# Value taps behind the inversion, a later weight split, and half of the first squares summed on VectorE, in a hybrid DeltaNet and attention block

## The chip, the cores and the metric

One Trainium2 chip, all 8 of its cores, one program on all of them. Every core gets its own frame of tokens (its own 128 tokens at the end of 1024 places, the earlier ones ahead of them) and all weights; the cores don't talk to each other. The metric is the device time in microseconds (us) of the slowest core. Engines: TensorE (PE) multiplies, VectorE (DVE) and ScalarE (ACT) work on rows, GpSimd (POOL) helps, SyncE (SP) issues transfers.

## The reference

For x of 1024 tokens x 1024, with 8 heads of 128 in either branch:

```
n = rmsnorm(x, norm1);  [dn q k v | dn a b | dn gate | sb q k v | merge gates] = n @ W_in
A: q, k, v = silu(causal_conv4(.)); q, k = l2norm(.); g = -exp(A_log) softplus(a + dt); beta = sigmoid(b)
   per chunk: L = strict_lower(k_beta k^T * decay);  u, w = (I + L)^-1 [v_beta | k_beta exp(g)]
   v_new = u - w S;  o = (q exp(g)) S + a_qk v_new;  S = S exp(g_last) + (k exp(g_last - g))^T v_new
   o_dn = rmsnorm(o) * silu(gate)
B: A[t,s] = sigmoid(z[t,s]) prod_{s<j<t} (1 - sigmoid(z[t,j])), z = q k^T / sqrt(128);  o_sb = A v
x = x + (sigmoid(gA) (o_dn P_A) + sigmoid(gB) (o_sb P_B)) W_out
x = x + W_down( silu(conv3(n2 W_up)_gate) * conv3(n2 W_up)_up ),  n2 = rmsnorm(x, norm2);  out = rmsnorm(x, norm_f)
```

## The kernel before

**Tiling.** Everything is held transposed, features on the 128 partitions and tokens along a row, in float32. The normed input is kept as a high and a low part (n1_hi, n1_lo), and so is each frame weight unit (w_hi made by `split_hi` on ACT, w_lo by `split_lo` on POOL, both from w_raw, with two buffers each). A product of a unit's block is three matmuls of 512 columns at L366, a "part"; a unit has 16 parts, two halves of 8.

**Slots.** Each head runs through 44 slots. In every slot each engine's program holds, one behind the other, what belongs to it: the delta rule of head h, the attention of head h, the early work for head h+1, and one or two parts of projection. `PARTS_IN_SLOT` spreads the parts; units per head are DN_K, DN_V, SB_V and, in the first eight slots of the next round, SB_K. DN_Q, DN_G and SB_Q are needed for the own tokens only (`own_products`, L331). A first pass of 44 slots ahead of the loop makes the keys and values of head 0; in it the input is normed too.

**The early work for a head** (`pe_early`, `act_early`, `vec_early`). At TURN_SLOT 31 the keys are transposed and squared (L610), the logarithm follows (L615), at slots 35 and 36 DVE makes decay rows (L747) and PE spreads them (L498), at 36 and 37 DVE and ACT form the decays (L769, L618), at 38 PE multiplies keys by keys (L525), and at 39 and 40 DVE makes the lower triangle (L778).

**The inversion.** `triangle_to_rows` on SP sends the triangle's 16x16 blocks to DRAM in eight transfers (L730) and fetches them back with one block per partition (L733). DVE inverts them in slots 2 to 4 of the head's own round (`vec_solve`), and `inverse_to_columns` (L738, L743) brings them back the same way. Only behind them, in slot 4, does DVE read the first half of SB_K out of its bank (nsk, L423), and PE needs this bank for DN_K in slot 8. From slot 12 on PE combines the blocks level by level (L567, L570, L576), and from slot 18 on the chunks follow. The values' last taps are in slot 0 of the round (L344, `TAP_SLOTS` with SLOTS = 44), their SiLU in slot 3, their transposes in slot 7 (L493).

**SP's order** for a round: load DN_K and DN_V of a head, its three own units (`load_own`, L278), the triangle of the head before, SB_V, the inverse of the head before, SB_K. `load_unit` (L273) waits until the unit two ahead has been split in both parts, so a split's slot decides when the load behind it is issued. The split of SB_K stands one slot behind the values' last part (`splits_at`, slot 33), and the load of the next head's DN_V waits for it.

**The last head** has no projections to run beside it. PE's filler there are the 16 merge gates, 128 blocks spread by `gate_steps` from slot 9 on. The program is in two blocks, and all engines meet between slots 8 and 9 of this head; the inverse is sent behind this meeting. A gate's weights lie in a ring of five.

**The first pass.** For the norm, ACT and POOL square x by pieces of 128x512, PE sums them with a matrix of ones (`sum_squares`, L1157), ACT takes roots, PE turns them, DVE inverts them (L1328) and PE spreads them (`token_factors`). The decay inputs a and b are 32 more columns, in eight groups between value parts (`between`), read by DVE (L1374), transposed (L1213) and turned into decays.

Of the kernel before, what the change touches and what calls it, by code (L numbers as in the profile page):

```python
# [14 lines left out]
P = 128  # L15
# [43 lines left out]
def projection_parts():  # L59
# [3 lines left out]
    def frame(u):  # L63
# [12 lines left out]
ROWS_SLOT = 36  # L76
Q_TURN_SLOT = 38
V_TURN_SLOT = 7
# [18 lines left out]
def delta_steps():  # L97
    pe = ["gq", "v0", "v1", "qk"]
    act = ["ck", "kd0", "kd1", "eg", "eT", "vb0", "vb1"]
    dve = ["T", "at", "cq"]  # L100
    pool = [f"C{level}" for level in range(FIRST_LEVEL, LEVELS)]
    for level in range(FIRST_LEVEL, LEVELS):
        pe += [f"P{level}", f"X{level}", f"Y{level}"]
        act += [f"P{level}", f"K{level}"]
        dve += [f"X{level}", f"Y{level}"]
# [33 lines left out]
def build(nc, x_t, norm1, w_frame, w_own, w_ab, conv, a_log, dt_bias, dn_norm, w_tail, norm2,  # L139
# [17 lines left out]
    with whole:  # L157
# [101 lines left out]
        def own_unit(h, u):  # L259
            return OWN_UNITS * h + u  # L260
# [51 lines left out]
        def splits_at(h, t):  # L312

            made = []
            for u in range(BIG_UNITS):
# [3 lines left out]
                if t == HALF_DONE[u, 1] + 1 and U < BIG_UNITS * HEADS:  # L319
                    made.append(U)  # L320
# [54 lines left out]
        def act_silus(act, h, t):  # L375
# [4 lines left out]
            if t == QG_SILU:  # L380
                act.wait_ge(q_taps, DN_TAPS * (h + 1))
                act.activation(nq[:, O0:2 * P], nq[:, O0:2 * P], ACT.Silu).then_inc(silus, 1)
                act.wait_ge(own_read, own_unit(h, DN_G) + 1)
# [149 lines left out]
        def pe_delta(pe, h, t):  # L533
# [6 lines left out]
            if t == V_TURN_SLOT:  # L540
                pe.wait_ge(silus, step(h, SILUS, "v1"))
                for i in (0, 1):
                    pe.wait_ge(delta_act, step(h, D_ACT, f"kd{i}"))
                    turn(i, side_bank[i], nv, delta_products)
            if t == 8:
                pe.wait_ge(early_act, step(h, E_ACT, "sqq"))
                for n, cols in OWN_COLS.items():
                    mm = pe.matmul(dbank[0][:, 2 * P + cols.start:2 * P + cols.stop], ck[:, chunk(n)], nq[:, cols],
                                   start=True, stop=True)
                mm.then_inc(delta_products, 1)  # L550
            level, part = level_at(t)
# [54 lines left out]
        def act_early(act, h, t):  # L606
# [6 lines left out]
            if t == TURN_SLOT + 3:  # L613
# [20 lines left out]
        def act_delta(act, h, t):  # L634
# [20 lines left out]
            if t == V_TURN_SLOT:  # L655
                for i in (0, 1):
                    act.wait_ge(delta_products, step(h, D_PE, f"v{i}"))
                    for q in range(4):
                        n = 4 * i + q
                        last = out(vb[:, chunk(n)], side_bank[i][:, chunk(q)], scale=col(BETA, n))  # L660
                    last.then_inc(delta_act, 1)
            level, part = level_at(t)
            if part == 0:
# [8 lines left out]
                out(there, kept).then_inc(delta_act, 1)  # L672
            n, part = chunk_at(t)
# [1104 lines left out]
```

## Time and profile before

| | |
|---|---|
| median of 3 runs | 881.94 us (877.36 to 882.86) |
| the profiled execution | 878.53 us |
| its span on the slowest core | 876.7 us (cores 869.9 to 876.7) |
| PE, PE weight loads | 822.3 us (94%), 697.9 us (80%) |
| DVE, ACT, POOL | 518.5 us (59%), 383.0 us (44%), 217.6 us (25%) |
| DMA | 93.92 MB, mean 107 GB/s |

The span is the time from the first to the last instruction of a core; what the execution takes beyond it lies before and after. A time at the head of a row is counted from the span's start. The value in brackets behind a row is the engine's idle time just before it and what ended it. Line numbers are those of the kernel before.

### The profile page before, as it was taken

What the parts mean: (1) busy time and instruction counts of PE and PEld (TensorE: products, weight loads), DVE (VectorE), ACT (ScalarE), POOL (GpSimd) and SP (SyncE); (2) the same over time, 40 slices, a digit from 0 to 9 for tenths busy, and PEclk for the clock granted to TensorE, in tenths of its full rate; (3) what the DMA queues carried; (4) which work ended last, traced back from release to release, by engine and by line L of the source; (5) the groups of instructions that cost most, each with busy time, mean ns of one, the idle gap of its engine ahead of it and who ended that gap; (6) DMA issues with size and microseconds to landing.
All of it is one profiled execution on the core that took longest, in us unless ns stands there. A gap on an engine that the chain in (4) does not pass through costs nothing. (4 is left out here: it accounts for less than half of the span.)

```text
span 876.7 us, 14176 instructions; the slowest of 8 cores (869.9 to 876.7 us)
## 1 busy us (share of the span) xinstructions
PE 822.3 (94%) x5408; PEld 697.9 (80%) x5408; DVE 518.5 (59%) x1126; ACT 383.0 (44%) x879; POOL 217.6 (25%) x182
## 2 busy tenths in 40 slices
PE   5878899999999999999999999999997999999997
PEld 3547688877887887788788778878886999999996
DVE  6343746485566648556664855666472422498886
ACT  6316533564454356446435644643562320323333
POOL 3611212131131213113121311312110100165654
PEclk9998899999999999999999999999998999999999
DMA  8400410211041021203102210411206829799993
GB/s 247 143 24 1 126 31 25 97 36 50 1 126 31 25 94 37 51 1 110 47 25 81 51 50 1 122 36 30 93 10 192 295 98 285 232 312 326 316 314 114
DMA packets 41554, 93.92 MB, mean 107 GB/s; under 512 B 21776, under 2 KB 24080, under 8 KB 35728
## 3 DMA queue, kind: packets, MB, share of 16 engines
q1 hardware_dynamic: 41488, 93.02, 34.6%
q8 instruction: 43, 0.70, 0.3%
q14 instruction: 23, 0.19, 0.1%
HBM read 91.43 MB, written 1.57 MB: 106 GB/s over the span
## 5 line engine op out<-in xcount | busy, mean ns | idle before, releaser
L366 PE MATMUL psum<-n_hi,w_hi 128*128 128x512 f32 x512 | 228.0, 445 | 18.9 <-DVE n_lo L1322 10.5
L366 PE MATMUL psum<-n_hi,w_lo 128*128 128x512 f32 x512 | 203.1, 397 | 0.0
L366 PE MATMUL psum<-n_lo,w_hi 128*128 128x512 f32 x512 | 202.9, 396 | 0.0
L290 POOL TENSOR_TENSOR w_lo<-w_raw,w_hi 128x1024 fp32r<-128x1024 f32 x31 | 75.2, 2426 | 256.0 <-ACT w_hi L284 238.6
L366 PEld LDWEIGHTS psum<-n_hi,w_hi 128*128 128x128 f32 x512 | 98.2, 192 | 38.5 <-issue 24.1
L366 PEld LDWEIGHTS psum<-n_hi,w_lo 128*128 128x128 f32 x512 | 97.4, 190 | 22.6
L366 PEld LDWEIGHTS psum<-n_lo,w_hi 128*128 128x128 f32 x512 | 98.5, 192 | 14.3 <-issue 2.6
L1542 PEld LDWEIGHTS psum<-scratch,ring 128*128 128x128 f32 x704 | 81.8, 190 | 2.0 <-issue 0.5
L1542 PE MATMUL psum<-scratch,ring 128*128 128x130 f32 x704 | 82.3, 275 | 0.3 <-DVE scratch L1688 0.3
L331 PE MATMUL psum<-n_own,wo 128*128 128x130 f32 (+1 forms) x544 | 71.1, 284 | 0.8 <-PEq L1038 0.8
L331 PEld LDWEIGHTS psum<-n_own,wo 128*128 128x128 f32 x544 | 67.4, 198 | 1.3 <-DVE nsk L423 0.9
L1692 DVE SCALAR_TENSOR_TENSOR scratch<-scratch,taps 128x128 f32<-128x128 f32 x88 | 64.1, 728 | 3.4 <-DVE scratch L1688 0.3
L636 ACT ACTIVATE vnew<-psum 128x128 f32<-128x128 f32 x64 | 18.2, 284 | 94.6 <-PE psum L587 94.5
L828 DVE COPY scratch<-psum 128x512 f32<-128x512 f32 x24 | 16.6, 692 | 69.7 <-PE psum L570 69.7
L837 DVE SCALAR_TENSOR_TENSOR rr<-psum,tab,scratch 128x128 f32<-128x128 f32 x56 | 19.5, 349 | 61.8 <-PE psum L581 61.8
L1529 POOL TENSOR_TENSOR w_lo<-ring,w_hi 128x1024 fp32r<-128x1024 f32 x15 | 36.2, 2414 | 76.1 <-ACT w_hi L1627 76.1
L636 ACT ACTIVATE R<-psum 64x256 f32<-64x256 f32 x48 | 18.2, 380 | 78.3 <-PE psum L567 78.0
L875 POOL TENSOR_TENSOR scratch<-scratch,level_mask 128x512 f32<-128x512 f32 x24 | 31.6, 1333 | 69.0 <-PE psum L567 58.7
L344 DVE SCALAR_TENSOR_TENSOR nv<-pre,cwt,nv 128x512 f32<-128x512 f32 x48 | 45.4, 945 | 1.1
L842 DVE SCALAR_TENSOR_TENSOR S<-S,tab,psum 128x128 f32<-128x128 f32 x48 | 16.5, 343 | 47.7 <-PE psum L599 47.7
L344 DVE SCALAR_TENSOR_TENSOR nk<-pre,cwt,nk 128x512 f32<-128x512 f32 x48 | 44.0, 917 | 0.4
L636 ACT ACTIVATE scratch<-psum,tab 128x128 f32<-128x128 f32 x128 | 34.7, 381 | 11.4 <-PE psum L493 11.4
(265 smaller groups left out, 1471.5 us busy)
## 6 DMA issues: line engine op xcount, KB each, us to landing
ring<-w_tail SPq DMA_DIRECT2D x45, 1024.0 KB, 7.3
wo<-w_own SPq DMA_DIRECT2D x34, 512.0 KB, 7.0
w_raw<-w_frame SPq DMA_DIRECT2D x32, 512.0 KB, 3.9
scratch<-x_t SPq DMA_DIRECT2D x16, 256.0 KB, 8.7
w_raw<-w_own SPq DMA_DIRECT2D x6, 512.0 KB, 6.6
blocks_out<-scratch SPq DMA_DIRECT2D x64, 8.0 KB, 1.5
scratch<-blocks_in SPq DMA_DIRECT2D x64, 8.0 KB, 2.0
x_own<-x_t SPq DMA_DIRECT2D x1, 520.0 KB, 13.9
```

The costliest lines, as they stand in the source:

```text
L290: pool.tensor_tensor(w_lo[U % 2][:, :, :], w_raw[U % 2][:, :, :], w_hi[U % 2][:, :, :].bitcast(F32), ALU.subtract).then_inc(lo_split, 1)
L331: mm = pe.matmul(own_bank(O, width), weights[:, k, :], act_rows[:, k, QOWN - width:QOWN], start=(k == 0), stop=(k == KB - 1))
L344: v.scalar_tensor_tensor(out=y, in0=x, scalar=w[:, DN_TAPS - 1 - j:DN_TAPS - j], in1=y, op0=ALU.mult, op1=ALU.add).then_inc(taps, 1)
L366: mm = pe.matmul(gemm_bank[half], w[U % 2][:, k, :], a[:, k, halves(half)], start=(k == 0 and j == 0), stop=(k == KB - 1 and j == 2))
L636: return act.activation(dst, src, func, **kw)
L828: v.tensor_copy(X[:, 0:T // 2], dbank[1]).then_inc(delta_vec, 1)
L837: v.scalar_tensor_tensor(out=rr[:, :], in0=dbank[1][:, chunk(0)], scalar=col(NBEG, n), in1=vb[:, chunk(n)], op0=ALU.mult, op1=ALU.add).the ...
L842: v.scalar_tensor_tensor(out=S[:, :], in0=S[:, :], scalar=col(EGLAST, n), in1=dbank[1][:, chunk(2)], op0=ALU.mult, op1=ALU.add).then_inc(d ...
L875: pool.tensor_tensor(Cs[level % 2][:, 0:T // 2].rearrange("p (n b s) -> p n b s", n=TB, b=nb), dec.rearrange("p (n b r s) -> p n b r s", n ...
L1529: pool.tensor_tensor(d_lo[f % DOWN_RING][:, :, :], landed(pool, down_unit(f)), d_hi[f % DOWN_RING][:, :, :].bitcast(F32), ALU.subtract).th ...
L1542: mm = pe.matmul(tail_bank(q)[:, 0:OWN], w[:, k, :], src[:, k, :], start=(k == 0), stop=(k == KB - 1))
L1692: v.scalar_tensor_tensor(out=cv[i], in0=upre[i][:, HALO - j:OWN - j], scalar=w[:, 2 - j:3 - j], in1=cv[i], op0=ALU.mult, op1=ALU.add).then ...
```

## The change

Seven edits, made together.

1. *Values.* The second half's last two taps go from slot 0 to slots 5 and 6, the SiLU from slot 3 to 8, the two transposes with their scaled copies from slot 7 to 13 and 15, between the levels.
2. *Splits.* The split of SB_K goes from slot 33 to 38. The logarithm of the key sums goes from slot 34 to 33.
3. *Queries.* Their last taps and SiLU come a few slots sooner.
4. *First pass, keys.* All early work of head 0 is done four slots sooner.
5. *First pass, squares.* The second half's eight square pieces are added up by DVE, seven adds of 128x512, and PE sums them in one product instead of eight.
6. *First pass, decay inputs.* Four groups of eight products instead of eight groups of four; reads in slots 18 and 19, transposes at 20 instead of 23, sums at 26 instead of 31.
7. *Last head.* 40 of the 128 gate blocks are spread over slots 9 to 11, where 14 stood, the other 88 over the slots from 12 on.

```diff
+FIRST_EARLIER = 4
-V_TURN_SLOT = 7
+V_TURN_SLOTS = (13, 15)
-             (DN_V, 0): (30, 34, 42, 43), (DN_V, 1): (33, 43, SLOTS, SLOTS)}
-Q_TAPS = (25, 28, 30, 30)
+             (DN_V, 0): (30, 34, 42, 43), (DN_V, 1): (33, 43, SLOTS + 5, SLOTS + 6)}
+Q_TAPS = (25, 27, 27, 28)
-K_SILU, QG_SILU, V_SILU = 28, 31, 3
+K_SILU, G_SILU, V_SILU = 28, 31, 8
+SPLIT_SLOTS = {DN_V: 38}
...
-                if t == HALF_DONE[u, 1] + 1 and U < BIG_UNITS * HEADS:
+                if t == SPLIT_SLOTS.get(u, HALF_DONE[u, 1] + 1) and U < BIG_UNITS * HEADS:
...
-            if t == TURN_SLOT + 3:
+            if t == TURN_SLOT + 2:
                 act.wait_ge(early_act, step(h, E_ACT, "sqk"))
...
-            AB_TURN = HALF_DONE[DN_V, 0] + 2
-            SUMS_SLOT = AB_TURN + 8
+            AB_PARTS, AB_READ, AB_TURN, SUMS_SLOT = 4, (18, 19), 20, 26
...
+                    def sum_added():
+
+                        pe.wait_ge(x_added, KB - 1)
+                        pe.matmul(dbank[1], ones[:, :], squares(0), start=True, stop=True).then_inc(x_ss, 1)
...
-                        pe_early(pe, 0, t)
+                        pe_early(pe, 0, t + FIRST_EARLIER)
...
+                    def add_squares(k):
+                        v.wait_ge(x_sq_pool if k % 2 else x_sq_act, KB // 2 + k // 2 + 1)
...
+                        v.tensor_tensor(squares(0), squares(0), squares(k), ALU.add).then_inc(x_added, 1)
                     for i in range(2 * KB):
                         low_part(i // KB, i % KB)
-                        if i == FACTORS_AFTER:
-                            factors(0)
+                        if KB + 2 <= i:
+                            add_squares(i - KB - 1)
+                    add_squares(KB - 1)
+                    factors(0)
...
+            STEPS_AHEAD = 5 * KB
...
-                steps, slots = GATES * KB, MERGE_SLOT - LAST_SLOTS
+                steps, ahead, slots = GATES * KB, LEVEL_SLOT - LAST_SLOTS, MERGE_SLOT - LEVEL_SLOT
+                def made(u):
+                    if u <= LEVEL_SLOT:
+                        return max(0, STEPS_AHEAD * (u - LAST_SLOTS) // ahead)
+                    return min(steps, STEPS_AHEAD + (steps - STEPS_AHEAD) * (u - LEVEL_SLOT) // slots)
```

What the numbers do to the order shows in three places. First ACT, in the round of a middle head, from the squares of the key sums to those of the queries. Before:

```order
L610 ACTIVATE scratch,sums<-psum 128x128 x7
L284 ACTIVATE w_hi<-w_raw 128x1024 [waits gemm_halves,raw_landed1]
L636 ACTIVATE vnew<-psum 128x128 [waits delta_products]
L615 ACT_TABLE_LOAD
L615 ACTIVATE logs<-sums,eps 128x8 [waits early_act]
L636 ACTIVATE vnew<-psum 128x128 [waits delta_products]
L618 ACT_TABLE_LOAD
L618 ACTIVATE scratch<-scratch 128x1024 [waits early_vec]
L620 ACTIVATE inv<-logs 128x8 [waits early_act]
```

The same place now:

```order
L619 ACTIVATE scratch,sums<-psum 128x128 x7
L624 ACT_TABLE_LOAD
L624 ACTIVATE logs<-sums,eps 128x8 [waits early_act]
L645 ACTIVATE vnew<-psum 128x128 [waits delta_products] x2
L627 ACT_TABLE_LOAD
L627 ACTIVATE scratch<-scratch 128x1024 [waits early_vec]
L629 ACTIVATE inv<-logs 128x8 [waits early_act]
L289 ACTIVATE w_hi<-w_raw 128x1024 [waits gemm_halves,raw_landed1]
```

The split (w_hi) stood ahead of the logarithm and two chunk copies (vnew); now it stands behind both, behind the exponential of the decays and behind inv. SP's order is unchanged: the load that waits for this split still stands ahead of the triangle's transfers.

Second DVE, at the start of a head's round; decT are the own tokens' decays, the L787 row is the first of the inversion. Before, the two last taps (nv, x2) ahead of them:

```order
L344 SCALAR_TENSOR_TENSOR nv<-pre,cwt,nv 128x512 [waits conv_taps,gemm_read]
L747 SCALAR_TENSOR_TENSOR rows<-logs,tab 128x2 [waits early_act]
L344 SCALAR_TENSOR_TENSOR nv<-pre,cwt,nv 128x512 [waits conv_taps] x2
L815 SCALAR_TENSOR_TENSOR decT<-psum,rows,neg_mask 128x2 [waits delta_act]
L815 SCALAR_TENSOR_TENSOR decT<-psum,rows,neg_mask 128x128
L787 TENSOR_SCALAR scratch<-scratch 64x8 [waits early_pool,triangle_back]
```

The end of the inversion now:

```order
L725 TENSOR_REDUCE scratch<-scratch 64x64 [waits early_vec]
L716 TENSOR_TENSOR scratch<-scratch 64x512 [waits early_vec]
L730 TENSOR_REDUCE scratch<-scratch 64x8x8 [waits early_vec]
L431 TENSOR_TENSOR nsk<-psum,rstd_rows 128x512 [waits gemm_halves]
L349 SCALAR_TENSOR_TENSOR nv<-pre,cwt,nv 128x512 [waits conv_taps] x2
L431 TENSOR_TENSOR nsk<-psum,rstd_rows 128x512 [waits gemm_halves]
```

The two taps moved behind the whole inversion and behind the first read of SB_K, and stand ahead of the second.

Third PE in the last head, between the meeting of the engines and the first level (L567, now L576), with one row for some blocks of a gate. Before:

```order
L331 MATMUL psum<-n_own,wo 128x130 [waits own_read,own_landed0,gemm_read]
L331 MATMUL psum<-n_own,wo 128x130 x3
L893 MATMUL psum<-identf,nsv 128x128 [waits early_vec,gemm_read]
L893 MATMUL psum<-identf,nsv 128x128 x7
L331 MATMUL psum<-n_own,wo 128x130 x4
L331 MATMUL psum<-n_own,wo 128x130 [waits own_read,own_landed1]
L331 MATMUL psum<-n_own,wo 128x130 x5
L567 MATMUL psum<-scratch 64x64 [waits inverse_back,delta_vec,delta_pool,delta_act]
```

Now, from the transposes of the attention's values (nsv) on:

```order
L902 MATMUL psum<-identf,nsv 128x128 x7
L336 MATMUL psum<-n_own,wo 128x130 x3
L336 MATMUL psum<-n_own,wo 128x130 [waits own_read,own_landed2]
L336 MATMUL psum<-n_own,wo 128x130 x7
L336 MATMUL psum<-n_own,w_raw 128x130 [waits own_read,gate_in0]
L336 MATMUL psum<-n_own,w_raw 128x130 x7
L336 MATMUL psum<-n_own,w_raw 128x130 [waits own_read,gate_in1]
L336 MATMUL psum<-n_own,w_raw 128x130 x7
L576 MATMUL psum<-scratch 64x64 [waits inverse_back,delta_vec,delta_pool,delta_act]
L576 MATMUL psum<-scratch 64x64 x7
L579 MATMUL psum<-identf,scratch 128x128 x4
L336 MATMUL psum<-n_own,wo 128x130 [waits own_read,own_landed0]
```

Five gates (with thirteen blocks ahead of these rows) now stand ahead of the first level, and the sixth begins right behind it.

## Rows read from the trace of the kernel before

**Rows 1.** The page's PE line, and what PE waited for in total, times, longest.

```profile
PE 822.3 (94%) x5408; PEld 697.9 (80%) x5408; DVE 518.5 (59%) x1126; ACT 383.0 (44%) x879; POOL 217.6 (25%) x182
...
PE psum L498 <- DVE rows L747: 12.1, 9, 3.8
...
PE psum L366 <- DVE nsk L423: 4.6, 6, 0.8
```

**Rows 2.** Timeline of PE in a middle head: start, us, engine, what, [idle before].

```profile
474.02 1.09 PE L498 MATMUL psum<-identf,rows 128*128 128x128 f32 x8 [0.67 <-DVE rows L747]
...
496.93 1.09 PE L493 MATMUL psum<-identf,nv 128*128 128x128 f32 x8 [0.23 <-ACT nv L390]
...
500.61 0.47 PE L366 MATMUL psum<-n_hi,w_hi 128*128 128x512 f32 x1 [0.75 <-DVE nsk L423]
...
507.38 0.69 PE L567 MATMUL psum<-scratch 128*64 128x64 f32 x16 [0.16 <-issue]
```

**Rows 3.** Timeline of ACT in the same stretch.

```profile
470.38 1.11 ACT L284 ACTIVATE w_hi<-w_raw 128x1024 fp32r<-128x1024 f32 x1
...
479.30 0.19 ACT L620 ACTIVATE inv<-logs 128x8 f32<-128x8 f32 x1
```

**Rows 4.** Timeline of POOL in the same stretch.

```profile
471.56 2.38 POOL L290 TENSOR_TENSOR w_lo<-w_raw,w_hi 128x1024 fp32r<-128x1024 f32 x1 [0.48 <-ACT w_hi L284]
```

**Rows 5.** Timeline of DVE: one row of the first pass, two of the middle head.

```profile
29.64 2.29 DVE L1322 SCALAR_TENSOR_TENSOR n_lo<-scratch,ck,n_hi 128x512 fp32r<-128x512 f32 x1 [2.90 <-ACT n_hi L1239]
...
473.29 0.74 DVE L747 SCALAR_TENSOR_TENSOR rows<-logs,tab 128x8 f32<-128x8 f32 x2 [0.49 <-ACT logs L615]
...
493.98 0.15 DVE L787 TENSOR_SCALAR scratch<-scratch 64x8 f32<-64x8 f32 x1
```

**Rows 6.** Timeline of SP's queue in the middle head: time of issue.

```profile
474.01 0.33 SPq L273 DMA_DIRECT2D w_raw<-w_frame  x1
...
484.18 3.64 SPq L730 DMA_DIRECT2D blocks_out<-scratch  x8
```

**Rows 7.** DMA issues by line, KB each, median us to landing: start, then 470 to 500.

```profile
ck<-dt_bias SPq DMA_DIRECT2D x1, 4.0 KB, 9.3
...
wo<-w_own SPq DMA_DIRECT2D x3, 512.0 KB, 7.6
...
blocks_out<-scratch SPq DMA_DIRECT2D x8, 8.0 KB, 1.5
...
scratch<-blocks_out SPq DMA_DIRECT2D x1, 64.0 KB, 2.5
```

**Rows 8.** Busy us of each engine in two stretches; the last two numbers are DMA.

```profile
476.00:483.00 7.00, 7.00 (x48) 6.19 (x47) 2.48 (x10) 3.05 (x6) 0.00 (x0) 1.00 0.91 296
483.00:484.00 1.00, 1.00 (x7) 0.83 (x6) 1.00 (x5) 0.46 (x4) 0.00 (x0) 1.00 0.06 21
```

**Rows 9.** The same view behind a long wait; third number from the end is PE's clock.

```profile
87.70:91.70 4.00, 4.00 (x15) 3.54 (x16) 2.18 (x9) 1.12 (x2) 0.00 (x0) 0.57 0.51 133
```

**Rows 10.** Timeline of PE in the first pass and first round.

```profile
17.59 1.02 PE L1157 MATMUL psum<-nsk,ones 128*128 128x512 f32 x2
...
39.03 0.47 PE L366 MATMUL psum<-n_hi,w_hi 128*128 128x512 f32 x1 [2.57 <-DVE pre L423]
...
103.83 0.43 PE L498 MATMUL psum<-identf,rows 128*128 128x128 f32 x2 [3.85 <-DVE rows L747]
...
116.58 0.48 PE L366 MATMUL psum<-n_hi,w_hi 128*128 128x512 f32 x1
```

**Rows 11.** Timeline of the last head: SP's queue and PE.

```profile
653.46 0.46 SPq L738 DMA_DIRECT2D blocks_in<-scratch  x1
655.49 2.40 PE L331 MATMUL psum<-n_own,wo 128*128 128x130 f32 x20
...
662.33 5.30 SPq L310 DMA_DIRECT2D wo<-w_own  x2
664.24 1.12 PE L567 MATMUL psum<-scratch 128*64 128x64 f32 x16 [6.35 <-DMA scratch<-blocks_in]
```

More of the change, by code:

```diff
@@ L539, in pe_delta @@
                 as_rows(dbank[1], rows[:, 0, :], (TB - 2, TB - 1), delta_products)
[L540 to L544, printed above, removed]
             if t == 8:
                 pe.wait_ge(early_act, step(h, E_ACT, "sqq"))
+                pe.wait_ge(delta_act, step(h, D_ACT, "ck"))
                 for n, cols in OWN_COLS.items():
@@ L550, in pe_delta @@
                 mm.then_inc(delta_products, 1)
+            for i in (0, 1):
+                if t == V_TURN_SLOTS[i]:
+                    pe.wait_ge(silus, step(h, SILUS, "v1"))
+                    pe.wait_ge(delta_act, step(h, D_ACT, f"kd{i}"))
+                    turn(i, side_bank[i], nv, delta_products)
             level, part = level_at(t)
@@ L672, in act_delta @@
                 out(there, kept).then_inc(delta_act, 1)
+            for i in (0, 1):
+                if t == V_TURN_SLOTS[i]:
+                    act.wait_ge(delta_products, step(h, D_PE, f"v{i}"))
+                    for q in range(4):
+                        n = 4 * i + q
+                        last = out(vb[:, chunk(n)], side_bank[i][:, chunk(q)], scale=col(BETA, n))
+                    last.then_inc(delta_act, 1)
             n, part = chunk_at(t)
@@ L1172, in token_factors @@
                         tr.then_inc(x_rows, 1)
-                    SUMS_AFTER = {i: [i - SUMS_LAG] for i in range(SUMS_LAG, 2 * KB + SUMS_LAG)}
                     def between(u, i):
@@ L1183, in between @@
                             return
-                        for n in SUMS_AFTER.get(j, []):
-                            sum_squares(n // KB, n % KB)
-                        for half in (0, 1):
-                            if j == KB * (half + 1) + SUMS_LAG + 2:
+                        if 0 <= j - SUMS_LAG < KB:
+                            sum_squares(0, j - SUMS_LAG)
+                        if j == 2 * KB:
+                            sum_added()
+                        for half, first in ((0, KB + SUMS_LAG + 1), (1, 2 * KB + 2)):
+                            if j == first:
                                 std_columns(half)
-                            if j == KB * (half + 1) + SUMS_LAG + 4:
+                            if j == first + 2:
                                 token_factors(half)
-                        if u != DN_V or i >= KB:
+                        if u != DN_V or i >= AB_PARTS:
                             return
@@ L1194, in between @@
                             pe.wait_ge(tab_dve, TAB_DVE["wlow"])
-                        for piece in (2 * i, 2 * i + 1):
+                        for piece in range(2 * KB // AB_PARTS * i, 2 * KB // AB_PARTS * (i + 1)):
                             half, k = piece // KB, piece % KB
@@ L1464, in build @@
             MERGE_SLOT = HALO_SLOT + 13
+            STEPS_AHEAD = 5 * KB
             def gate_steps(t):
-                steps, slots = GATES * KB, MERGE_SLOT - LAST_SLOTS
-                first, last = (max(0, min(steps, steps * (u - LAST_SLOTS) // slots)) for u in (t, t + 1))
+                steps, ahead, slots = GATES * KB, LEVEL_SLOT - LAST_SLOTS, MERGE_SLOT - LEVEL_SLOT
[3 more added lines that the diff above has]
+                    return min(steps, STEPS_AHEAD + (steps - STEPS_AHEAD) * (u - LEVEL_SLOT) // slots)
+                first, last = made(t), made(t + 1)
                 blocks_k = [divmod(i, KB) for i in range(first, last)]
```

50 lines of the change are left out of this document (27 added, 23 removed).

## The prediction

> **What bounds the kernel now.** Three views, in this order. The page's busy shares and the list of what TensorE (PE) waited for: PE is busy 822.3 of 876.7 us, and its idle time stands in a few repeated waits [rows 1]. So a microsecond counts here only if PE works or waits through it. Then the timeline of one middle head, to see which chain ends each of these waits [rows 2 to 6]. Then the SyncE (SP) queue and its transfers, since the chain that brings the inverse back runs through DRAM [rows 6 to 8]. The profiled execution took 878.53 us, 1.8 more than its span; it lies 3.4 below the median, 881.94.
>
> In a middle head PE waits four times: 0.67 us for the decay rows at 474.02, 0.23 for the values' SiLU at 496.93, 0.75 at 500.61 before the key projection can reuse its bank (VectorE, DVE, reads nsk only after the inversion), and 0.16 for the inverse at 507.38 [rows 2]. The first wait ends with DVE's rows at 473.29, which end as GpSimd's (POOL's) w_lo split 471.56 + 2.38 = 473.94 ends; that split follows ScalarE's (ACT's) w_hi split at 470.38 [rows 3 to 5]. The third ends 6.63 us after the inversion starts (493.98 to 500.61) [rows 2, 5].
>
> **What the change does in the middle heads.** The split of slot 33 goes to slot 38, and the logarithm goes a slot ahead. The wait of 0.67 falls away, because neither split is left ahead of the rows. With the last two value taps behind the inversion and the values' transposes at slots 13 and 15, the 0.23 falls away too. Their PE work (0.8 of the 1.09 us listed at 496.93, as the next products overlap it) only moves.
>
> But SP's queue is in program order. Behind the split wait stand one value weight load (474.01) and three own loads, and behind these the eight transfers of the triangle (484.18), which the inversion needs [rows 6]. So each queue entry moves with the split. How late? ACT can take the new split only after the slot-37 exponentials (inv at 479.30 + 0.19, so 479.4 with overlap, less 0.67 for PE's earlier arrival: 478.7). From w_hi start to the load took 474.01 - 470.38 = 3.63 us [rows 3, 6]. The load then issues at 482.4, where it was 474.01. The four loads move 2 MB: the DMA share is 0.91 from 476 to 483 and 0.06 afterwards, so they end 9.0 us after the first issue [rows 8], in the new kernel at 491.4. Before, they were gone 1.1 us ahead of the triangle. Now the triangle is ready at 483.5 with all of them in front.
>
> Do small transfers overtake? The nearest row says no: at the start a 4 KB load issued behind several MB took 9.3 us to land, where the 8 KB transfers of the triangle take 1.5 [rows 7]. I take the row at its word: one queue, served in turn. The Trainium skill says the same in "DMA: Bandwidth & Descriptors", section "Queues, rings and completion order": descriptors of one issuing engine are consumed in ring order on each DMA engine. By that rule this change costs time, by its opposite it gains; the 9.3 us agree with the rule.
>
> So the triangle lands at 491.4 + 1.3 (own transfer and landing, from the 1.5 of a free queue; bounds 0.7 to 2) = 492.7, its way back takes 2.5 [rows 7], the inversion starts at 495.2 (493.98 before), and PE gets its bank at 495.2 + 6.63 = 501.8. PE arrives at 500.61 - 0.75 - 0.67 - 0.23 - 0.8 = 498.16. It waits 3.7 us instead of 0.75. The wait for the inverse stays about as it is, since both sides move by the same amount. Long waits also cost clock: after PE's wait of some 3.5 us that ended at 87.70 the granted clock was 0.57 over 4 us [rows 9], the lower level, 1.2 GHz, for most of them, which is 4 x 0.43 = 1.7 us lost. I take 1.8 with a little behind the window (bounds 0 to 2.5). Per middle head: 3.7 + 1.8 - (0.67 + 0.23 + 0.75) = +3.85. There are six (the bank wait stands six times in [rows 1], and the bulk loads stand ahead of the triangles of heads 1 to 6): **+23.1 us**. If the queue were no obstacle, the decay exponential, not the taps, would start the inversion at about 492.65, the bank wait would be 1.2 and each head would gain 0.45.
>
> **First head.** Seven sums of squares of 512 columns leave PE: 1.02 us is listed for one (17.59 [rows 10]), some 0.86 net of what overlaps it. Five lie ahead of the key's last block. The adds that replace them (about 0.65 us each on DVE, by estimate below the 0.75 to 1.5 that its three-operand passes of 512 columns take; a gain on DVE is excluded, since they are new work) are covered by DVE's idle time except the last two, which stand behind n_lo at 29.64, itself held to 31.93 [rows 5]. PE therefore waits some 2.7 us for the factors and starts the values 2.4 us sooner than at 39.03 [rows 10]. The decay inputs in four parts let PE reach its transposes with three value blocks fewer done, while DVE's chain behind the second factors keeps its length: an estimated 3 us net there. Keys four slots ahead, without POOL's split beside the row steps, leave the wait for the first rows about as long, ahead of less work, and remove that of 3.85 at 103.83 [rows 10]. I estimate 97 instead of 103.83 for the next decay rows, and 1.8 less clock loss. That would be 8.7. It is given back at the same place as above: the triangle of head 0 is ready four slots sooner, but stands behind the same four loads, which wait for the split of slot 38. By the same arithmetic (logarithm of the query sums at 89.7, load at 93.3, loads gone at 102.3, inversion 106.3) the bank comes at 113, PE arrives at 107.3, and with the moved transposes and the clock it is 115.6 against 116.58, where that key product starts now [rows 10]. Sum for the first head: **-1 us** (bounds -9 and +5).
>
> **Last head.** No bulk but two loads stand ahead of its triangle; the inversion starts as before. The value taps and SiLU now end the first program block (all engines meet there), 1.45 us later: two taps of 0.75. The inverse was sent right behind that meeting, at 653.46, and PE waited 6.35 us for it until 664.24 [rows 11]. In the new kernel PE has 40 gate blocks instead of 14 to do there, 0.224 us each (ten of them are the 20 rows at 655.49, with an overlap at the end [rows 11]): with the transposes 0.9 + 9.0 us from 655.1, and a slow-clock loss of 1.8, it is at 666.7, when the inverse (665.7) is there. So +2.4; then 26 blocks fewer behind, -5.8; the values' transposes, +0.8; no clock loss after the wait, -1.8; and the sixth gate's weights, issued right behind the inverse (662.33 before [rows 11], so 663.8) with some 5 us to land, about 1 us late, +1.0. With the 0.67 of this head's rows: **-4 us** (bounds -6 and +2).
>
> **Sum.** 876.7 - 1 + 23.1 - 4 = 894.8 us span, 896.6 with the 1.8 around it, against 878.53 for the profiled execution: 1.021 of it. On the median that ratio gives 900; I forecast 898, between the two.
>
> **Rivals.**
> - The queue lets the small transfers through (faster; it decides at this point: if the triangle lands by about 490.6 instead of 492.7, where PE's wait is 1.6 us and costs no clock,, a middle head is at its old length). For it: the loads are spread over 16 DMA engines, which also work at a share below 1. Against it: the 4 KB load of 9.3 us. Time: first head -5, middle heads 6 x -0.45 = -2.7, last head -4: 878.5 - 11.7 = 867.
> - The queue holds them, but PE's waits cost no clock. For it: the waits of 0.7 in the middle heads cost none, and nothing between 0.8 and 2.5 was seen there. Against it: 3.7 lies closest to the wait ahead of [rows 9], not to the short ones that cost nothing. Seven losses of 1.8 less: 897 - 12.6 = 884; on the median 886. Loads that drain 2 us faster come to the same region.
> - A new bound in the last head: the gate's weights arrive with four ring loads of 1 MB behind one another (their landing was not measured in such a burst), or the meeting of the engines moves more: up to +8, 905 or more.
> - The change does nothing measurable: gains of the first and last head equal the stalls. That needs middle heads of +1; the triangle would have to land near 491.5 and the waits cost no clock.
>
> **How the numbers follow.** The forecast 0.55 (its own range 889 to 905), the clock rival 0.15, the faster rival 0.2, no effect 0.05, worse than 905 0.05. A change of this kernel under 1% can't be told from none; that is 873 to 891. Faster by over 1%: the faster rival, 0.2. Within 1%: the clock rival, most of it, and no effect, 0.17. Slower: 0.63. The range reaches down to the middle of the faster rival, whose lower half and the worst case it leaves out: 867 to 905.
>
> **What would show it.** Right: PE's largest repeated wait is the one for nsk, 3 to 4.5 us in six or seven heads, with DVE waiting for a transfer ahead of the inversion; the triangle's way out lands 8 us and more after its first issue; the granted clock dips once per head; the waits for rows are gone. Wrong: triangle transfers that land in 1.5 us beside running loads; nsk waits of 1 us; or a split that issues its loads well ahead of 482 in the frame used here.

## The result, and the profile after

The changed kernel takes 902.24 us (median of 4 runs, 895.67 to 908.77), the kernel before 882.13 in the same measurement: a ratio of 1.024, interval 1.015 to 1.033. It is slower. The profiled execution took 895.67 us, its span on the slowest core, core 0, is 893.9 us. The first four kernels under The experiments ran on a chip where the clock of some or all cores was lowered for long stretches, the kernel before included, so of them only the lengths of the heads 3 to 6 are compared, which were free of it.

The page's PE line of the changed kernel, answering to [rows 1]:

```profile
PE 825.2 (92%) x5394; PEld 703.0 (79%) x5394; DVE 503.8 (56%) x1133; ACT 386.2 (43%) x881; POOL 216.8 (24%) x182
```

What PE waited for on core 0: total, times, longest.

```profile
PE psum L371 <- DVE nsk L431: 30.3, 7, 6.4
...
PE psum L506 <- DVE rows L756: 3.7, 1, 3.7
PE psum L336 <- PEq L1046: 3.0, 1, 3.0
PE psum L336 <- DMA wo<-w_own: 2.4, 1, 2.4
```

L371 is the projection (L366 before), L506 the decay rows (L498 before), L336 the own products and gates. The wait for nsk was 4.6 us in six heads, and is 30.3 in seven; the waits for rows shrank from nine to one. These two lines alone tell where the time went, and what was gained.

SP's queue in a middle head (issue times), and DVE and PE there:

```profile
416.11 0.33 SPq L278 DMA_DIRECT2D w_raw<-w_frame  x1
416.49 1.40 SPq L283 DMA_DIRECT2D wo<-w_own  x3
417.93 4.11 SPq L739 DMA_DIRECT2D blocks_out<-scratch  x8
427.23 0.46 SPq L742 DMA_DIRECT2D scratch<-blocks_out  x1
```

```profile
429.34 0.17 DVE L796 TENSOR_SCALAR scratch<-scratch 64x8 f32<-64x8 f32 x1 [2.94 <-DMA scratch<-blocks_out]
```

```profile
435.93 0.76 PE L371 MATMUL psum<-n_hi,w_hi 128*128 128x512 f32 x1 [4.29 <-DVE nsk L431]
```

The four loads now stand right ahead of the triangle's eight transfers [rows 6]. The fetch, which waits until all eight have landed, is issued 9.3 us after the first of them; before it was 5.1 us, from 484.18 [rows 6] to this row of the same queue:

```profile
489.24 0.46 SPq L733 DMA_DIRECT2D scratch<-blocks_out  x1
```

DVE then waits for the fetch in each of the seven heads (1.5 to 5.3 us), which it never did before, and PE waits 4.29 us for the bank. The transfers' median landing, 1.5 us in [rows 7], is in the changed kernel:

```profile
blocks_out<-scratch SPq DMA_DIRECT2D x64, 8.0 KB, 5.3
```

Whether the bytes ahead are really what holds them can be read from the packets that moved in single microseconds (queue: packets, MB, share of the 16 DMA engines), 422 to 423:

```profile
q1 hardware_dynamic: 117, 0.41, 101.5%
```

and 423 to 424:

```profile
q1 hardware_dynamic: 849, 0.28, 109.9%
```

From 419 to 423 there are 103 to 117 packets per us, nearly 4 KB each on the average; the small ones of the triangle come in a burst, in a us of 849 packets, only when the loads are running out. Behind the wait the clock drops; busy us of the engines from 435.93 to 441.93, with PE's granted clock as the third number from the end:

```profile
435.93:441.93 6.00, 6.00 (x21) 4.85 (x22) 2.26 (x5) 1.85 (x3) 2.37 (x1) 0.59 0.16 22
```

That is 6 x 0.41 = 2.5 us lost, where the six us behind the wait of 0.75 before were at clock 1.00:

```profile
500.61:506.61 6.00, 6.00 (x31) 5.04 (x32) 2.77 (x3) 1.22 (x3) 2.41 (x1) 1.00 0.17 23
```

To compare heads I use the start of the first level (L567 before, L576 now), and the first product of the final merge (L1542, L1577). Before, slowest core:

```profile
123.14 0.69 PE L567 MATMUL psum<-scratch 128*64 128x64 f32 x16
...
584.22 0.69 PE L567 MATMUL psum<-scratch 128*64 128x64 f32 x16 [0.25 <-DMA scratch<-blocks_in]
...
708.90 1.13 PE L1542 MATMUL psum<-o_sb,ring 128*128 128x130 f32 x8 [0.69 <-issue]
```

After, slowest core (684.85 is the first level of the last head):

```profile
121.27 0.69 PE L576 MATMUL psum<-scratch 128*64 128x64 f32 x16
...
602.68 0.69 PE L576 MATMUL psum<-scratch 128*64 128x64 f32 x16
...
684.85 0.69 PE L576 MATMUL psum<-scratch 128*64 128x64 f32 x16
...
725.38 1.13 PE L1577 MATMUL psum<-o_sb,ring 128*128 128x130 f32 x8 [0.69 <-issue]
```

| stretch, slowest cores | before | after | difference | predicted |
|---|---|---|---|---|
| to the first level of head 0 | 123.1 | 121.3 | -1.9 | -1 |
| six heads, to the first level of head 6 | 461.1 | 481.4 | +20.3 | +23.1 |
| to the merge | 124.7 | 122.7 | -2.0 | -4 |
| to the end | 167.8 | 168.5 | +0.7 | 0 |
| span | 876.7 | 893.9 | +17.2 | +18.1 |

### The profile page after: what moved, and what is told of

Read it like the earlier page. It is cut to its first block and busy times, and to the rows that moved or that the text cites. A ratio compares the mean times of both kernels' runs of the same rounds, so it can differ in the third digit from the quotient of the medians.

```text
span 893.9 us, 14181 instructions; the slowest of 8 cores (882.9 to 893.9 us)
## 1 busy us (share of the span) xinstructions
PE 825.2 (92%) x5394; PEld 703.0 (79%) x5394; DVE 503.8 (56%) x1133; ACT 386.2 (43%) x881; POOL 216.8 (24%) x182
## 5 line engine op out<-in xcount | busy, mean ns | idle before, releaser
L371 PE MATMUL psum<-n_hi,w_hi 128*128 128x512 f32 x512 | 232.3, 454 | 40.3 <-DVE nsk L431 30.3
L371 PE MATMUL psum<-n_lo,w_hi 128*128 128x512 f32 x512 | 208.1, 406 | 0.0
L371 PE MATMUL psum<-n_hi,w_lo 128*128 128x512 f32 x512 | 207.6, 406 | 0.0
L295 POOL TENSOR_TENSOR w_lo<-w_raw,w_hi 128x1024 fp32r<-128x1024 f32 x31 | 75.7, 2441 | 301.2 <-ACT w_hi L289 287.8
L371 PEld LDWEIGHTS psum<-n_hi,w_hi 128*128 128x128 f32 x512 | 101.3, 198 | 60.3 <-issue 45.7
L371 PEld LDWEIGHTS psum<-n_hi,w_lo 128*128 128x128 f32 x512 | 100.6, 197 | 23.9
L371 PEld LDWEIGHTS psum<-n_lo,w_hi 128*128 128x128 f32 x512 | 101.8, 199 | 14.8 <-issue 1.9
L1577 PEld LDWEIGHTS psum<-scratch,ring 128*128 128x128 f32 x704 | 81.8, 190 | 2.1 <-issue 0.5
L1577 PE MATMUL psum<-scratch,ring 128*128 128x130 f32 x704 | 82.3, 275 | 0.3 <-DVE scratch L1723 0.3
L336 PE MATMUL psum<-n_own,wo 128*128 128x130 f32 (+1 forms) x544 | 69.7, 280 | 5.4 <-PEq L1046 3.0
L336 PEld LDWEIGHTS psum<-n_own,wo 128*128 128x128 f32 x544 | 66.2, 195 | 6.3 <-DVE nsk L431 3.2
L1727 DVE SCALAR_TENSOR_TENSOR scratch<-scratch,taps 128x128 f32<-128x128 f32 x88 | 66.5, 755 | 3.4 <-DVE scratch L1723 0.3
L884 POOL TENSOR_TENSOR scratch<-scratch,level_mask 128x512 f32<-128x512 f32 x24 | 28.9, 1219 | 54.1 <-PE psum L576 52.8
L997 POOL TENSOR_TENSOR scratch<-scratch 128x511 f32<-128x511 f32 (+1 forms) x16 | 19.5, 1221 | 79.5 <-DVE scratch L977 55.5
```

Of the source, the lines that this page charges most:

```text
L295: pool.tensor_tensor(w_lo[U % 2][:, :, :], w_raw[U % 2][:, :, :], w_hi[U % 2][:, :, :].bitcast(F32), ALU.subtract).then_inc(lo_split, 1)
L336: mm = pe.matmul(own_bank(O, width), weights[:, k, :], act_rows[:, k, QOWN - width:QOWN], start=(k == 0), stop=(k == KB - 1))
L371: mm = pe.matmul(gemm_bank[half], w[U % 2][:, k, :], a[:, k, halves(half)], start=(k == 0 and j == 0), stop=(k == KB - 1 and j == 2))
L884: pool.tensor_tensor(Cs[level % 2][:, 0:T // 2].rearrange("p (n b s) -> p n b s", n=TB, b=nb), dec.rearrange("p (n b r s) -> p n b r s", n ...
L997: pool.tensor_tensor(b[:, first:last], b[:, first:last], k[:, first + 1:last + 1], ALU.mult).then_inc(attn_pool, 1)
L1577: mm = pe.matmul(tail_bank(q)[:, 0:OWN], w[:, k, :], src[:, k, :], start=(k == 0), stop=(k == KB - 1))
```

## The experiments

The table gives medians over the eight cores: the start of the first level in head 0, the distance from one head's first level to the next (heads 3 to 6), and the time from head 6's first level to the merge. The last column, the median landing of the triangle's eight transfers, is that of the slowest core. For the kernels whose names begin with a_ only the columns of a head and of the landing are to be compared. The ratios come from more than one chip, each from a measurement beside the kernel before.

| kernel | ratio to before (interval) | head 0 | a head | last | triangle lands in |
|---|---|---|---|---|---|
| before | 1 | 121.0 | 76.8 | 122.9 | 1.5 |
| changed | 1.024 (1.015 to 1.033) | 120.8 | 79.3 | 122.2 | 5.3 |
| changed, second measurement | 1.024 (1.019 to 1.028) | 120.5 | 79.5 | 122.8 | 5.5 |
| a_split33 | none | 117.1 | 77.3 | 125.5 | 1.6 |
| a_triangle_first | none | 115.7 | 75.9 | 122.9 | 1.5 |
| a_own_behind | 0.982 (0.975 to 0.989) | 115.6 | 76.0 | 122.6 | 1.9 |
| a_act_queue | 1.004 (0.996 to 1.012) | 117.3 | 79.5 | 123.1 | 5.5 |
| b_split38 | 1.011 (1.008 to 1.015) | 119.5 | 78.7 | 120.8 | 4.8 |
| t_own_last | 0.996 (0.994 to 0.998) | 114.8 | 76.2 | 123.3 | 1.6 |
| t_taps_front | 1.003 (1.002 to 1.004) | 117.1 | 78.1 | 123.3 | 1.5 |
| t_gates28 | 0.992 (0.989 to 0.996) | 114.8 | 76.3 | 121.9 | 1.5 |
| t_keys_late | 0.998 (0.996 to 1.000) | 115.7 | 76.1 | 123.5 | 1.5 |
| t_first_before | 1.001 (0.999 to 1.003) | 118.5 | 75.9 | 124.6 | 1.6 |
| t_turn11 | 0.990 (0.988 to 0.993) | 114.1 | 76.1 | 121.2 | 1.5 |

**1. The split back in its slot.**

```diff
-SPLIT_SLOTS = {DN_V: 38}
+SPLIT_SLOTS = {}
```

> The changed kernel with the split of SB_K back in slot 33, all else as changed. Queue theory (four bulk loads stand ahead of the triangle's transfers because their issue waits for the split): the loads are issued some 8 us sooner and are gone when the triangle is ready; its transfers land in 1.5 us (5.3 in the changed kernel), PE's wait for nsk in heads 1 to 6 falls from 4.0 us to 0.5 to 1.5 and costs no clock, a middle head takes 76 to 77 us instead of 80.0, the first head's key product comes near 107. The wait of 0.7 us for rows may be back. Ratio to the kernel before 0.990 (0.985 to 0.995). Rival, the value taps and SiLU behind the inversion are what holds the heads: the wait for nsk stays at 3 to 4 us and the ratio at 1.02.

Its SP queue, on core 3:

```profile
408.67 0.33 SPq L278 DMA_DIRECT2D w_raw<-w_frame  x1
409.05 2.05 SPq L283 DMA_DIRECT2D wo<-w_own  x3
418.83 3.63 SPq L739 DMA_DIRECT2D blocks_out<-scratch  x8
424.83 0.46 SPq L742 DMA_DIRECT2D scratch<-blocks_out  x1
```

```profile
PE psum L506 <- DVE rows L756: 8.6, 8, 2.8
PE psum L371 <- DVE nsk L431: 6.5, 5, 1.3
```

The loads have 10 us for themselves, the triangle lands in 1.6, the wait for nsk is 1.3 and a head takes 77.3 instead of 79.3 us. So the stall follows the split, not the value taps, which are behind the inversion here too. But the head is not below 77, as the rows wait comes back: eight times instead of once, 0.9 in the middle heads. The later split did bring what the prediction gave it, and took more.

**2. The order on SP alone.** The split stays in slot 38; only lines of SP's program move.

```diff
                             load_unit(sp, unit(h, DN_K))
+                            triangle_to_rows(sp, h - 1)
                             load_unit(sp, unit(h, DN_V))
-                            for u in range(OWN_UNITS):
-                                load_own(sp, own_unit(h, u))
-                        if h:
-                            triangle_to_rows(sp, h - 1)
                         load_unit(sp, unit(h, SB_V))
                         if h:
                             inverse_to_columns(sp, h - 1)
+                            for u in range(OWN_UNITS):
+                                load_own(sp, own_unit(h, u))
```

> The changed kernel, split of SB_K still in slot 38, but SP's program has the triangle's nine transfers ahead of the load of DN_V, and the three own loads behind the inverse's transfers. Queue theory: order on SP alone is the cause, so the stall goes although the split stays: triangle lands in 1.5 us, the inversion starts 1.3 us sooner than in the kernel before (its start is then set by the decay exponential), PE's wait for nsk about 1.2 us without clock loss, middle head 76.1 us. Ratio 0.987 (0.982 to 0.993). Rival, it is where the split stands on ACT and POOL: ratio stays 1.015 or more.

```profile
396.96 3.63 SPq L739 DMA_DIRECT2D blocks_out<-scratch  x8
402.88 0.46 SPq L742 DMA_DIRECT2D scratch<-blocks_out  x1
403.44 1.00 SPq L278 DMA_DIRECT2D w_raw<-w_frame  x2
```

(core 3.) The fetch follows 5.9 us after the first transfer instead of 9.3, and a head takes 75.9 us: below the kernel before, with the split as late as in the changed kernel. This is the run that separates the two theories: where the split stands on ACT and POOL costs nothing that a head's length shows, what it holds up in SP's queue costs it 3.4 us.

**3. A smaller dose.** The load of DN_V (0.5 MB) stays ahead of the triangle, the own loads (1.5 MB) go behind the inverse.

```diff
                             load_unit(sp, unit(h, DN_V))
-                            for u in range(OWN_UNITS):
-                                load_own(sp, own_unit(h, u))
-                        if h:
                             triangle_to_rows(sp, h - 1)
                         load_unit(sp, unit(h, SB_V))
                         if h:
                             inverse_to_columns(sp, h - 1)
+                            for u in range(OWN_UNITS):
+                                load_own(sp, own_unit(h, u))
```

> The changed kernel, with the three own loads (1.5 MB) behind the inverse's transfers; the DN_V load (0.5 MB), which waits for the split of slot 38, stays ahead of the triangle. A smaller dose of the same cause. Queue theory: 0.5 MB drains in 9.0 x 0.5/2 = 2.3 us from its issue, inside the 4 us in which SP issues the eight triangle transfers, so the last of them land in 1.5 to 2 us and nothing is left of the stall: ratio 0.988 (0.983 to 0.994), wait for nsk 1 to 1.5 us. If the wait for the split itself (SP standing still until both parts are split) were the cause, and not the bytes behind it, the ratio would stay at 1.015 to 1.02.

Landing 1.9 us, a head 76.0. SP still stands before the triangle until both parts of the split are made. So it is not SP's waiting, but the bytes issued right ahead: 2 MB hold the transfers, 0.5 MB are gone in time.

**4. Another queue.** The same four loads, issued by ACT in slot 40.

```diff
+        def late_loads(act, h, t):
+            if t == 40 and h < HEADS:
+                load_unit(act, unit(h, DN_V))
+                for u in range(OWN_UNITS):
+                    load_own(act, own_unit(h, u))
...
-                            load_unit(sp, unit(h, DN_V))
-                            for u in range(OWN_UNITS):
-                                load_own(sp, own_unit(h, u))
...
+                        late_loads(act, 1, t)
...
+                                late_loads(act, h + 2, t)
```

> The changed kernel, with the DN_V load and the three own loads issued by ACT in slot 40 instead of by SP; the bytes move at nearly the same time (issue some 2 us later) but stand in another queue than the triangle's transfers. If order within one queue is what holds the triangle: it lands in 1.5 to 2.5 us beside the running loads, the wait for nsk is 1 to 2 us, ratio 0.988 (0.983 to 0.995). If the 16 DMA engines being full is what holds it, in whatever queue: the triangle lands in 4 us or more, wait for nsk 3 us or more, ratio 1.01 to 1.02.

Core 0; ACT's queue:

```profile
422.25 0.33 ACTq L278 DMA_DIRECT2D w_raw<-w_frame  x1
422.63 1.42 ACTq L283 DMA_DIRECT2D wo<-w_own  x3
```

SP's:

```profile
423.44 4.03 SPq L745 DMA_DIRECT2D blocks_out<-scratch  x8
432.54 0.46 SPq L748 DMA_DIRECT2D scratch<-blocks_out  x1
```

No load stands ahead of the triangle in its queue now, and it lands as late as in the changed kernel: 5.5 us, the fetch 9.1 us behind the first, a head 79.5. Of the two answers put down, it is that of the full engines. The ratio, 1.004, is below the 1.01 that was expected with it; of this kernel the head's length counts. The packets show how. From 427 to 428 and from 429 to 430, q10 being ACT's queue and q1 SP's:

```profile
q10 hardware_dynamic: 104, 0.39, 94.9%
q1 hardware_dynamic: 96, 0.01, 6.6%
```

```profile
q1 hardware_dynamic: 884, 0.05, 59.6%
q10 hardware_dynamic: 39, 0.10, 27.7%
```

With two queues the engines take about one packet of each in turn: 96 small packets beside 104 of nearly 4 KB. The triangle is cut into about a thousand packets (884 in this one us), so at a hundred per us a queue of its own helps it little until the loads have run out. The same section of the Trainium skill that the prediction names ("DMA: Bandwidth & Descriptors", "Queues, rings and completion order") says that an engine goes round the queues it has work for, packet by packet. The two nearly equal counts agree with that, if a packet of the profile is a packet of this rule, which no run here shows.

The turns are not the whole of it. Issued from 423.44 on, the triangle has none of its packets moving before 426.6, 3.2 us later; over all cores and the heads 1 to 6 it is 3.2 to 5.5 us, and in the kernel before it was 0.8 in this place (485.00 after 484.18). What holds them so long in a queue of their own, no run tells.

**5. The split alone, in the kernel before.** `SPLIT_SLOTS = {DN_V: 38}` and nothing else.

> The kernel before, with only the split of SB_K moved from slot 33 to 38. If that move alone makes the stall: the triangle's transfers land in 5 us or more instead of 1.5, the inversion starts some 1.2 us later (495.2 against 493.98 in the frame of the prediction), the wait for the rows (0.67) goes, PE's wait for nsk is 2 to 3 us instead of 0.75 with some clock lost behind it, a middle head takes 78 to 79.5 us instead of 76.8. Ratio 1.018 (1.008 to 1.028). Rival, the stall needs the moved value taps too: ratio below 1.005.

Slowest core (L367 is the projection):

```profile
PE psum L367 <- DVE nsk L424: 15.1, 5, 5.6
```

Ratio 1.011, a head 78.7 (+1.9): one number makes a head nearly 2 us longer, and the value taps are not needed for it. In the changed kernel a head gets 2.5 to 2.7 longer, most likely since PE comes to the same late bank sooner there. Of the whole loss the ratio shows the number to cause under half by itself (1.1 of 2.4%), as head 0 and the last head are 1.5 and 2.1 us shorter in b_split38 than before.

**6. The own loads later still.** As 2, but the own loads stand behind the load of SB_K.

> The changed kernel with the triangle's transfers ahead of the load of DN_V, and the three own loads behind the load of SB_K, so that nothing large is issued right behind the inverse's eight transfers. In the variant with the own loads right behind the inverse these landed in 2.9 us (2.0 in the kernel before) and PE waited up to 2.3 us at the first level on some cores. Expected: landing back at 2.0, no such wait, middle head 75.8 us on all cores, ratio 0.985 (0.978 to 0.992). Rival: the longer landing comes from the later reading of DN_V or SB_V, and stays.

Ratio 0.996 where 0.985 was expected: 2.8 points below the changed kernel, by the order of SP's program alone, and just faster than before. The inverse lands in 2.5 us on the slowest core (2.0 before on the slowest) and in 1.8 to 3.2 us on the eight, and PE waits for it on every core, from 1.2 us in two heads (core 4, where a head takes 75.7) to 9.8 us in seven (core 7, the slowest, 77.2). The rival holds here: it is not the own loads. Which of the later loads it is stays open.

**7. The taps ahead of the inversion again.** As 6, with slots SLOTS, SLOTS and V_SILU 3.

> As t_own_last, with the values' last two taps back ahead of the inversion (slot 0) and their SiLU in slot 3; the transposes stay at slots 13 and 15. By the prediction's numbers the decay exponential lets the inversion start 1.3 us sooner than two taps do (492.65 against 493.98): so here the wait for nsk goes from 1.3 us to 2 to 2.6, and a middle head from 75.8 us to 76.8 to 78 (the upper end if clock is lost). Ratio 0.008 to 0.015 above t_own_last. If the taps' place does not matter, as the triangle or the decay exponential is what comes last, both are equal.

The wait for nsk in the heads 1 to 6 is 2.0 to 2.1 us instead of 1.3, and a head takes 78.1 instead of 76.2: 0.8 of wait and, behind it, a lower clock. One such wait on core 3 and the six us after it, and another that cost nothing:

```profile
420.97:426.97 6.00, 6.00 (x24) 4.84 (x25) 1.25 (x3) 0.95 (x2) 1.10 (x1) 0.72 0.15 20
499.04:505.04 6.00, 6.00 (x30) 5.04 (x31) 1.23 (x3) 1.09 (x2) 1.08 (x1) 1.00 0.12 19
```

6 x 0.28 = 1.7 us are lost in the first. So moving the taps was worth more than the 0.45 us per head that the prediction gave all edits together without the stall, because it keeps the wait short enough to cost no clock; behind the stalled triangle none of it was to be seen.

**8. Fewer gates ahead of the last head's first level.** As 6, with `STEPS_AHEAD = 28`.

> As t_own_last, with 28 instead of 40 gate blocks ahead of the last head's first level. In the changed kernel PE reached that level with 40 blocks some 3 us after the inverse could be there, and then waited 2.4 us for the sixth gate's weights. With 28: first level 2.5 us sooner, the weights are there when they are needed (12 more blocks stand ahead of them), the blocks themselves only move. Last head 2 to 3 us shorter than in t_own_last on cores that waited there, ratio 0.002 to 0.003 below it. Rival: PE now waits for the inverse instead, nothing gained.

Last head 121.9 instead of 123.3, ratio 0.992 instead of 0.996 (their intervals, 0.989 to 0.996 and 0.994 to 0.998, overlap a little). The wait for the gate's weights, 1.5 to 4.2 us on five of the cores of t_own_last, is left on one.

**9. The first pass.** As 6, with `FIRST_EARLIER = 0`; and as 6, with the first pass wholly as before.

> As t_own_last, with the early work of head 0 in its old slots (edit 4 undone), all else kept. In t_own_last the first level of head 0 is reached at 113 to 117 us, in the kernel before at 120 to 123. The prediction gave most of the first pass's gain to the squares (2.4) and the decay inputs (3), little to the keys themselves. Expected: first level of head 0 at 116 to 118, later heads as in t_own_last, ratio 0.002 to 0.004 above it. Rival: the keys' earlier place is what counts (it also takes the second wait for rows, 3.85 us, away): first level at 120 or later, ratio 0.006 above.

> As t_own_last, with the whole first pass as it was (edits 4, 5 and 6 undone: squares summed by PE, decay inputs in eight groups, keys in their old slots). Expected: first level of head 0 at 120 to 122 us, a mean of 5 to 6 us later than in t_own_last, later heads as there; ratio 0.006 to 0.007 above t_own_last, about 1.002. If the first pass gives nothing once the triangle is free, equal to t_own_last.

Head 0 reaches its first level at 114.8 in t_own_last, 115.7 with the keys late, 118.5 with the old pass. So keys give 0.9, squares and decay inputs 2.8 together; 3.7 where 5 to 6 were expected. Each is a median of eight cores in one execution, and the cores of t_own_last lie between 113.3 and 116.9, so the 0.9 is no more than a hint. The other 2.5 of the 6.2 us ahead of the kernel before come from the edits and the order that remain in t_first_before. In the changed kernel 5.7 of the 6.2 are given back at head 0's triangle (120.5).

**10. The first transposes ahead of the first level.** As 8, with `V_TURN_SLOTS = (11, 13)` and the lists of steps that go with it.

> As t_gates28, with the values' two transposes in slots 11 and 13 instead of 13 and 15: the first stands ahead of the first level again, where PE waited 0.5 to 1.4 us for the inverse on the cores that have the longer landing. Expected: that wait 0.5 us shorter per head, first level otherwise the same, ratio 0.990 to 0.992 (t_gates28: 0.992). Rival: the SiLU or the scaled copies are not ready by slot 11 and PE waits for them: no gain or 0.5 us per head lost.

Ratio 0.990 (0.988 to 0.993), median 869.19 us. PE's waits for the inverse add up to 4.9 us a core, mean of eight, against 6.6 in t_gates28, 0.2 us a head of the 0.5 expected; the heads' length, 76.1 against 76.3, shows hardly a difference, and the intervals of both kernels overlap. What is measured is that this version beats both kernels: by 1.0% the one before, and by 3.3% the changed one (0.990 / 1.024), which ran beside it:

> The changed kernel itself, unchanged, on the same chip as these three, for direct comparison. Expected: ratio to the kernel before 1.018 to 1.026, wait for nsk 3 to 5 us in six or seven heads.

## Why the prediction was right, and where not

It said 898 us and slower; the result is 902.24, the ratio 1.024 where the sum gave 1.021. That the span fits so closely, 893.9 for 894.8, is in part luck: in the table above the first head is 0.9 us and the middle heads are 2.8 us below their terms, the last head is 2.0 and the tail 0.7 above.

*The queue in the middle heads.* Right in its place, and near in its size on the slowest core. On core 0 the wait for nsk in heads 1 to 6 is 5.48, 4.66, 3.43, 4.29, 3.14 and 2.81 us, a mean of 4.0 where 3.7 was worked out. The clock lost in the six us behind them is 1.95 on the average, where 1.8 was taken. From the first load's issue to the fetch of the triangle the prediction had 10.3 us; it is 427.23 - 416.11 = 11.1. Over all eight cores these waits are shorter, 3.3 us on the average, and a head is 2.5 to 2.7 longer in the table of medians, not 3.4: the 3.85 of the sum is high for most cores. The waits for rows and for the values' SiLU went away. By these terms a head would be 4.3 longer; it is 3.4. The wait for the inverse, 0.2 a head before, is gone as well, which the prediction had left as it was, and PE's work without its waits is some 0.4 us shorter in t_own_last than before (75.7 - 1.3 against 76.5 - 1.65); what is in that no run tells.

*"One queue, served in turn."* The row of 9.3 us was read rightly for this kernel, where all transfers stand in one queue, and the packets agree with the rule of the Trainium skill ("DMA: Bandwidth & Descriptors", "Queues, rings and completion order"): while the loads run there are 7 to 16 small ones per us among about 100 (3 to 15 beside the loads of before), and the burst comes behind them. But as an explanation of the cost it was too narrow: a_act_queue took the loads out of the queue and the stall stayed. What a_act_queue and a_own_behind show is the price of full DMA engines with a transfer of a thousand packets to squeeze in.

*The wait costs clock.* Right, and the rival that denied it is refuted: seven of seven long waits on core 0 cost 1.6 to 2.5 us each. Shorter waits cost it too than the rows of before could show: in b_split38 a wait of 1.61 us on core 2 cost as much (1.7 us) as one of 3.05 in the changed kernel, while one of 1.61 on core 4 of b_split38 cost nothing.

*The queue lets the small transfers through.* Its time of 867 was a forecast for a kernel without the stall. a_triangle_first and t_own_last are such kernels: t_own_last is at 0.996, where 867 would be 0.987 of the profiled time. So the gain outside the stall was put too high. (The 0.982 of a_own_behind is not to be set against it; its heads are as long as those of t_own_last, 76.0 and 76.2.) Of its terms, the middle heads gain 0.6 instead of 0.45, the first level of head 0 comes 6.2 us sooner instead of 5, but the last head gives nothing (122.9 before, 123.3) instead of 4. And where some cores gain (859.2 us of span is the fastest of t_own_last, 869.9 the fastest before), the slowest, which sets the time, waits for the inverse.

*First head.* -1.9 for -1. Most places on the way there were right: the values start at 36.62 for 39.03, the next decay rows stand at 96.22, predicted 97, PE comes to the bank at 113.13 - 6.45 = 106.7, predicted 107.3, and gets it at 113.13, predicted 113:

```profile
36.62 0.77 PE L371 MATMUL psum<-n_hi,w_hi 128*128 128x512 f32 x1 [1.29 <-DVE pre L431]
...
113.13 0.77 PE L371 MATMUL psum<-n_hi,w_hi 128*128 128x512 f32 x1 [6.45 <-DVE nsk L431]
```

Two sizes were off and cancelled: the four loads were issued at 90.93 instead of 93.3, and from there to the fetch of the triangle (103.26) it took 12.3 us instead of 10.3. The clock, 1.7 us lost, was lost behind this wait, while the key product itself was put at 115.6 with the clock in it.

*Last head.* Two terms were mis-sized. The meeting of the engines was given +1.45; it is +2.2, and t_taps_front, which has the taps ahead, shows 1.5 us of idle time there instead of 3.0, so the taps are 1.5 and the other 0.7 is something else. And the sixth gate's weights were given 1.0 us, with some 5 us to land; PE waited 2.36, as the three loads of gate weights issued from 680 to 688 took 8.8 us to land (median), beside loads of the tail's ring:

```profile
673.51 4.51 PE L336 MATMUL psum<-n_own,wo 128*128 128x130 f32 x26 [3.00 <-PEq L1046]
...
688.48 0.94 PE L336 MATMUL psum<-n_own,wo 128*128 128x130 f32 x6 [2.36 <-DMA wo<-w_own]
```

From the meeting to the first level PE took 11.3 us, predicted 11.6. The slowest core of before was moreover the one with the longest last head (124.7; the median is 122.9), so even the -2.0 of the table is mostly that core's: over all cores it is -0.7 and -0.1 in the two measurements. So more of the 4 us is missing than these two terms make up, and for that part the cause is open.

## What to carry to other kernels

A split, a copy or any other step whose end releases a weight load has a second effect, in the issue queue: before it is moved, look at what stands behind that load in the same program, and above all at transfers of many small pieces that something waits for. Issue these ahead of the bulk; giving the bulk a queue of its own did not free them here while the engines were full. And size a new wait with the clock behind it: here 0.8 us more of idle PE (1.30 to 2.07) made a head 1.9 us longer.

## What was not expected of the hardware

- In a_act_queue two queues share the DMA engines by packets, not by bytes: 96 packets that together had 0.01 MB beside 104 with 0.39 MB in the same us, and 884 small ones in a us when the large were running out. Before the sharing began, the small ones had stood 3.2 us behind their issue (0.8 in the kernel before).
- Of PE's waits for nsk, all up to 1.30 us (12 on two cores of before, 14 on two of t_own_last) were followed by six us of clock 1.00. Of 18 waits of 2.05 to 2.09 us (heads 1 to 6 on three cores of t_taps_front), 15 cost 1.7 us and 3 nothing. Those of 2.5 us and more on three cores of the changed kernel cost 1.6 to 2.8 us each, no more for 6.45 us (1.7) than for 2.49 (1.7). The length of a wait alone does not settle it: in b_split38 waits of 1.61 and 2.39 us on core 4 and of 2.29 on core 5 cost nothing in the six us behind them, and one of 1.61 us on core 2 cost 1.7.
